# Grouped attention: the probabilities are scaled on ScalarE, by a factor that VectorE makes

**Trace summary.** The page is one execution under the profiler, slowest core; times in us unless marked ns, Lnnn a source line. Parts: engine busy times, 40 slices in busy tenths (PEclk is TensorE's granted clock), DMA queues, the critical chain, the costliest instruction groups (busy, mean ns, idle before and its releaser), DMA issues. The chain is left out here.

```text
span 3504.5 us, 38396 instructions
## 1 busy us (share of the span) xinstructions
PE 3233.8 (92%) x14296; PEld 2455.8 (70%) x14296; DVE 1794.2 (51%) x2495; ACT 696.9 (20%) x1434; POOL 1592.6 (45%) x834
## 2 busy tenths in 40 slices
PE   6999879989999999987998999979899998699998
PEld 5888655467888788865545788857766765568886
DVE  4313596644324531349665432356455877555525
ACT  2101102331001110110234100123323444121101
POOL 4656540026666566654001665635423322046664
PEclk9999989999999999998999999989879998689999
DMA  3323311002323232332100232322211111113322
GB/s 120 108 84 104 109 62 39 1 29 86 114 79 105 81 112 80 105 109 66 39 1 25 84 111 83 106 79 90 86 37 61 55 43 37 51 61 108 97 82 75
DMA packets 65485, 263.13 MB, mean 75 GB/s; under 512 B 7390, under 2 KB 8606, under 8 KB 63808
## 3 DMA queue, kind: packets, MB, share of 16 engines
q1 hardware_dynamic: 61344, 238.86, 21.1%
q10 hardware_dynamic: 4000, 22.37, 1.7%
HBM read 259.10 MB, written 2.10 MB: 75 GB/s over the span
## 5 line engine op out<-in xcount | busy, mean ns | idle before, releaser
L472 POOL TENSOR_SCALAR w_hi<-w_raw 128x1024 fp32r<-128x1024 f32 (+2 forms) x415 | 471.0, 1135 | 1854.5 <-PE psum L506 1606.1
L474 POOL TENSOR_TENSOR w_lo<-w_raw,w_hi 128x1024 fp32r<-128x1024 f32 (+2 forms) x415 | 1121.5, 2702 | 34.7
L504 PE MATMUL psum<-u_hi,w_hi 128*128 128x512 f32 x2368 | 943.5, 398 | 36.9 <-DVE u_lo L1581 32.1
L505 PE MATMUL psum<-u_lo,w_hi 128*128 128x512 f32 x2368 | 930.9, 393 | 0.0
L506 PE MATMUL psum<-u_hi,w_lo 128*128 128x512 f32 x2368 | 929.3, 392 | 0.0
L504 PEld LDWEIGHTS psum<-u_hi,w_hi 128*128 128x128 f32 x2368 | 450.1, 190 | 162.5 <-issue 44.9
L506 PEld LDWEIGHTS psum<-u_hi,w_lo 128*128 128x128 f32 x2368 | 450.5, 190 | 95.7
L505 PEld LDWEIGHTS psum<-u_lo,w_hi 128*128 128x128 f32 x2368 | 450.9, 190 | 94.9 <-issue 3.9
L504 PE MATMUL psum<-h_hi,w_hi 128*128 128x512 f32 x960 | 374.4, 390 | 5.6 <-DVE h_lo L1706 5.2
L506 PE MATMUL psum<-h_hi,w_lo 128*128 128x512 f32 x960 | 373.6, 389 | 0.0
L505 PE MATMUL psum<-h_lo,w_hi 128*128 128x512 f32 x960 | 373.5, 389 | 0.0
(11 more groups left out here) (287 smaller groups left out, 3693.7 us busy)
## 6 DMA issues: line engine op xcount, KB each, us to landing
w_raw<-in_w SPq DMA_DIRECT2D x335, 512.0 KB, 3.5
w_raw<-in_w SPq DMA_DIRECT2D x48, 768.0 KB, 4.2
w_raw<-in_w SPq DMA_DIRECT2D x32, 640.0 KB, 3.8
dft<-in_dft ACTq DMA_DIRECT2D x2, 2048.0 KB, 12.2
idft<-in_idft ACTq DMA_DIRECT2D x2, 2048.0 KB, 7.8
w_c<-in_w_c ACTq DMA_DIRECT2D x2, 2048.0 KB
x<-in_xt SPq DMA_DIRECT2D x1, 2048.0 KB, 8.6
decay<-in_decay ACTq DMA_DIRECT2D x2, 1024.0 KB, 6.0
```

Of the source, the lines that this page charges most:

```text
L472: pool.tensor_scalar(hi, raw, 1.0, 1.0, ALU.mult, ALU.mult).then_inc(w_hi_ready, 1)
L474: pool.tensor_tensor(lo, raw, hi.bitcast(F32), ALU.subtract).then_inc(w_split, 1)
L504: pe.matmul(out, hi[:, c, :], rhs_hi(c), start=(s == 0), stop=False)
L505: pe.matmul(out, hi[:, c, :], rhs_lo(c), start=False, stop=False)
```

**Timings so far.**

| what | value |
|---|---|
| median of 3 runs | 3494.77 us (3492.79 to 3507.03) |
| the profiled execution, its time | 3506.3 us |
| its span in the profile | 3504.5 us |
| TensorE matmul busy | 3233.8 us (92%) |
| VectorE busy | 1794.2 us (51%) |
| ScalarE busy | 696.9 us (20%) |
| GpSimd busy | 1592.6 us (45%) |
| grouped attention, from the first to the last step | about 2655 to 2990 us of the span |
| TensorE, VectorE, ScalarE busy in these 335 us | 308.7, 256.8, 140.3 us |

**Task.**

```python
def masked_softmax(s, mask):
    s = jnp.where(mask, s.astype(jnp.float32), -jnp.inf)
    m = jnp.max(s, axis=-1, keepdims=True)
    m = jnp.where(jnp.isfinite(m), m, 0.0)
    e = jnp.exp(s - m)
    return e / jnp.maximum(jnp.sum(e, axis=-1, keepdims=True), 1e-30)
...
        p_s = masked_softmax(s_s, key_pos <= t[:, None])
        o_s = jnp.einsum('bghqkl,bgqkld->bghqd', ...)
...
        p_w = masked_softmax(s_w, mask_w)
        o_w = jnp.einsum('bghqk,bgkd->bghqd', p_w.astype(q_b.dtype), v_b)
        return g_b[..., 0:1] * o_c + g_b[..., 1:2] * o_s + g_b[..., 2:3] * o_w
```

**Change tried.** ScalarE gets a new group of four instructions at the end of its order of each step, behind the exponentials of both units: it multiplies each probability tile in place by one factor per row. VectorE makes that factor (gate / sum, 128x2) in place of scaling the tiles itself, and signals it through a new semaphore.

```diff
+        factor_ready = sem("factor_ready")
...
# ScalarE, pairs(), at the end of a step
+                    for e in range(2 if s < steps else 0):
+                        u, k = units[2 * s + e], u0 + 2 * s + e
+                        act.wait_ge(factor_ready, k - u0 + 1)
+                        for b in range(2):
+                            keep = u["keep"][k % 4][b][:, 0:u["n"]]
+                            act.activation(keep, keep, ACT.Copy, scale=ri[:, k % 8, b:b + 1]).then_inc(p_norm, 1)
...
# VectorE, pairs()
                         link(dve.reciprocal(ri[:, j, 0:2], sums[:, j, 0:2]))
-                        for b in range(2):
-                            keep = u["keep"][k % 4][b][:, 0:n]
-                            dve.tensor_scalar(keep, keep, ri[:, j, b:b + 1], u["gate"][:, b:b + 1], ALU.mult,
-                                              ALU.mult).then_inc(p_norm, 1)
+                        dve.tensor_tensor(ri[:, j, 0:2], ri[:, j, 0:2], u["gate"], ALU.mult).then_inc(factor_ready, 1)
```

**Effect.** Run time went up by 1.9%.

| | median of 6 runs, us | lowest to highest |
|---|---|---|
| before | 3494.84 | 3492.79 to 3507.03 |
| after | 3559.73 | 3557.60 to 3573.22 |

The ratio is 1.0192 with a 95% interval of 1.0169 to 1.0215: the change costs 65 us, or 1.9%. (Ratios are worked out from all runs of both kernels, so they differ a little from that of the medians.) The forecast was 3500 us (3486 to 3514).

What follows compares the result with a forecast made beforehand. The prediction took TensorE to bound grouped attention. Its terms were 7.5 + 5 - 5.3 = +7 us, less a little for VectorE's sooner maxima, so +5 us: 3500 us, range 3486 to 3514.

Steps and rivals of the forecast that it cites:

- TensorE bounds grouped attention, and VectorE's scaling is hardly on its path: In grouped attention TensorE is busy 97.00 of 100 us; taking scaling off VectorE gains at most about 5.3 us.
- The worst place is between a step's last exponential and the next step's first turned tile: Behind a 512-key step, ScalarE's scalings and projection copy delay the first turned tile to 2781.7; TensorE stands still some 1.2 us.
- 1.2 us in four to eight steps, 0.2 us in the other 24: TensorE's added standstill per step: 5 to 10 us over the worst-placed steps, plus 5 us allowed for the others.
- VectorE's 128x1 sum takes 2.40 us beside GpSimd: Behind a 512-key step the last row sum runs alongside GpSimd's weight split, so the second unit's factor comes at 2779.3.

**Why the prediction was wrong.**

**The main cause.** The kernel is 65 us slower because ScalarE now stands still, at the end of a step, for a factor from VectorE, with its copy of the last projection queued behind that wait. TensorE may not begin the next projection in that bank before the copy is made. The plainest measure is the length of grouped attention in the trace, 319.5 us before the change and 382.5 us after it. With the copy put ahead of the scalings, and all else as in the changed kernel, it is 316.9 us (the kernel takes 3503.4 us, against 3507.1 for the kernel before on the same chip). With VectorE scaling as before and ScalarE only waiting at that place it is 377.7 us (kernel 3558.2). With ScalarE doing the added work there but not waiting for the factor it is 325.7 us (kernel 3495.8). So it is the wait at that place, and hardly the work. The factor in turn is late because VectorE's tiny instructions meet GpSimd's 2.35 us subtraction: with GpSimd alone made to begin that subtraction after the factor, grouped attention takes 332.9 us (kernel 3521.2).

**"TensorE bounds grouped attention, and VectorE's scaling is hardly on its path": right.** The forecast put the gain at about 5.3 us. With the copy ahead of the scalings, which keeps the relief of VectorE, grouped attention takes 316.9 us for 319.5: the relief is worth 2.6 us net of what the new order costs.

**"The worst place is between a step's last exponential and the next step's first turned tile": right place, wrong victim.** This is the step of the reasoning that failed. The forecast listed ScalarE's queue correctly: scale, copy the projection, copy the turned tile. It then priced only the last item, the turned tile, where the profile before showed waits. The item in the middle frees the bank in which TensorE wants to open its next projection, and TensorE reaches that sooner, right behind the scores. The profile before has no wait there at all, and the forecast gave the item no price. In fact the copy ended at 2776.91 us and TensorE began at 2777.20: 0.3 us of slack behind a 512-key step, and about 1.05 and 1.74 us behind the steps of 256 and 128 keys whose copy TensorE needs at once. After the change the first projection matmul waits 43.3 us in 15 waits for this copy, and the turns wait 21.3 us for 21.1 before, no more.

**"1.2 us in four to eight steps, 0.2 us in the other 24": wrong by the same step.** What it described exists: with the copy put first, the step behind 512 keys takes 12.59 us for 11.83, 0.8 us. In the changed kernel the steps behind 512 keys lose 5.5 to 6.2 us (four of them), those behind 256 keys about 4.0 (seven) and those behind 128 keys about 2.0 (four). That is 23.4 + 28.4 + 8.0 = 60 of the 63 us. These 15 steps are those whose projection goes to the bank that the copy of the step just before frees; in the step of 512 keys the bank had been freed long before, and it keeps its 12.2 us.

**"VectorE's 128x1 sum takes 2.40 us beside GpSimd": right, and applied too narrowly.** The forecast took it for the 512-key steps only. Elsewhere the new 128x2 product falls into the subtraction instead. Of the 64 products, 22 began inside one and took 2.2 us on average; the other 42 took 0.2. The product's own row in the trace of the kernel after (duration ns min/median/max):

```profile
L1873 DVE TENSOR_TENSOR ri<-ri,gates x64: 160/161/2241, 2646.3 to 3035.2; 128x2 f32<-128x2 f32 x64
```

Without that product (the gates left out) grouped attention takes 340.1 us for 382.5, so it stands for 42 of the 63 us. The kernel before had the same meetings: 22 of its scalings of one tile began inside a subtraction and took 2.4 us on average. They cost little then, since only a later turn of tiles needed the result, and for scaled tiles TensorE waited 5.3 us in all. The change didn't lengthen VectorE's delay; it put ScalarE, and behind ScalarE TensorE's bank, in line for it.

**A term that was left out: the clock.** Some 41.6 of the 62 us of the longer stretch are TensorE standing still, and 20.5 are its matmuls running longer. In the step with 3.85 us of standing still the granted clock is 1.00 up to 2798.60, 1.3 us after TensorE has started again, then 0.50 (1.2 GHz) for 3.4 us, and a matmul that took 0.40 us takes 0.63. Over the step it is 0.90 where it was 1.00. Without the wait (the same scalings by 1.0) grouped attention has its mean clock of 0.95 again. No stop was isolated for this alone, so the share of each is read from the traces.

A slip in the text ahead of the forecast: 27 of the 32 steps have a projection beside them, not 28. It changes none of the sums.

**What to carry to other kernels.**

Before putting work or a wait into an in-order engine, list everything queued behind it up to its next slack, and for each item ask who needs its result first; the profile's list of waits does not show a hand-over that is met with 0.3 us to spare. A wait for another engine in such a queue can cost far more than the work that it comes with: here four added scalings a step cost 6 us without the wait, and a wait at the same place without them cost 58. Let copies that free a bank for the bounding engine go first in the order.

**What the runs showed of the hardware.**

A VectorE instruction of one or two elements per partition can take as long as a long GpSimd instruction that it meets, and ends with it: 2.40 us beside a 2.39 us subtraction, for a sum that takes 0.22 otherwise. Not every form is held. Held were the 128x1 sum and the 128x2 product, each with two tensor operands in SBUF, and in the kernel before the scaling of SBUF tiles 128 to 384 wide. Not held in the changed kernel, when they began inside a subtraction, were the mask's addition in PSUM (0.42 us, 2 cases that also ended inside it), the reduction from PSUM (3 cases) and the reciprocal with its one 128x2 input (0.17 us, 2 cases).

The Trainium skill, page GPSIMD Engine Reference, section Specifications, says that GpSimd's SBUF interfaces are shared with VectorE, with contention for VectorE instructions that have two SBUF inputs or run in a 2-port perf mode; its page SBUF — State Buffer, section Who interferes with whom, calls the sharing of that port pair an exclusive lock. The trace agrees for the sum and the product, which have two SBUF inputs and waited out the whole subtraction. For the scaling, which has one tensor input, the Trainium skill would need the 2-port mode, which no row names.
